# First conditioning weights in blocks of 256 columns, and two weight units side by side

### What is the reference?

```python
cond = jax.nn.silu(c)
for i in range(DEPTH):                       # DEPTH = 2
    mod = cond @ ada_w[i] + ada_b[i]         # 1024 -> 6 * 1024
    sh_m, sc_m, g_m, sh_f, sc_f, g_f = [t[:, None, :] for t in jnp.split(mod, 6, axis=-1)]
    hm = _rms(x, norm_mix[i]) * (1.0 + sc_m) + sh_m
    ...
        y = _nsa_mixer(hm, nsa_w_in[j], ...) # parts = jnp.split(h @ w_in, ...): q, k_c, v_c, k_s, v_s, k_w, v_w, gate
    ...
    x = x + g_m * y.astype(x.dtype)
    hf = _rms(x, norm_ffn[i]) * (1.0 + sc_f) + sh_f
    x = x + g_f * _swiglu(hf, ffn_w_in[i], ffn_w_out[i])
return x
```

### What does the change do?

The conditioning weights of shift and scale now come as eight transfers of all 1024 rows by 256 columns (`ada_first[:, j, seg]`), scale before shift, so that each of four blocks completes two k tiles of both vectors. `x` and the bias and gain rows come first; behind each pair of blocks follows one weight buffer that now holds two k tiles of 1024 columns, which is `U_KVC` and `U_KVS` together. TensorE works block by block: block `q`'s two k tiles through both units, with the product of block `q + 1` in between. Four k tiles add up in four row groups of a bank, and a matmul with `group_heads` sums the groups and turns the row to columns. VectorE makes the scale and shift of a block as it comes; the vectors of the rest (`vec_rows`) move to GpSimd's queue and are turned in the last block. The six conditioning chunks that stood among the slots of the first two units go behind `U_KVW` (two), behind `U_QA` (two) and into `U_CMPV` (two); the transposes of the latent keys go into `U_KVW`.

```diff
-NSA_UNITS = {KVC0: 1024, KVS0: 1536, KVW0: 2048, QA0: 0, QB0: 512}
+NSA_UNITS = {KVW0: 2048, QA0: 0, QB0: 512}
...
 PIECES = ((0, 1), (1, 1), (2, 2), (4, 2), (6, 2))
+FIRST_PIECES = ((0, 2), (2, 2), (4, 2), (6, 2))
...
+            if s < KVW0:
+                return columns(nsa_w_in[0], s, 2, 1024, D), cut(2, D)
...
-            sp.dma_start(cond_rows[:], c_in[0].rearrange("(k p) -> k p", p=P)).then_inc(cond_landed, 16)
-            for a in range(KD):
-                pair, seg = divmod(a, 2)
-                src = ada_w[0].rearrange("(k p) n -> p k n", p=P)[:, 2 * pair:2 * pair + 2,
-                                                                  seg * D:(seg + 1) * D]
-                sp.dma_start(ada_first[:, a, :].rearrange("p (k n) -> p k n", k=2),
-                             src).then_inc(first_landed[a], 16)
-                if a == 3:
-                    sp.dma_start(x[:], x_in[0].rearrange("(t p) n -> p t n", p=P)).then_inc(x_in_done, 16)
+            firsts = (c_in[0], norm_mix[0], ada_b[0, 0:D], ada_b[0, D:2 * D])
+            for n, src in enumerate(firsts):
+                sp.dma_start(first_rows[n * KD:(n + 1) * KD, :],
+                             src.rearrange("(k p) -> k p", p=P)).then_inc(cond_landed, 16)
+            sp.dma_start(x[:], x_in[0].rearrange("(t p) n -> p t n", p=P)).then_inc(x_in_done, 16)
+            for j in range(BLOCKS):
+                for seg in (1, 0):
+                    c0 = seg * D + AQ * j
+                    sp.dma_start(ada_first[:, j, seg], ada_w[0].rearrange("(k p) n -> p k n", p=P)[
+                        :, :, c0:c0 + AQ]).then_inc(first_landed[2 * j + seg], 16)
+                src, dst = weight_slot(j)
+                sp.dma_start(dst, src).then_inc(landed[j], 16)
...
-            ins = nc.gpsimd.memset(ada_bias[:], 0.0)
-            ins.then_inc(bias_zero, 1)
-            pool.wait_ge(bias_zero, 1)
-            for seg in range(EARLY):
-                issue_bias(seg)
...
-            pool.wait_ge(first_landed[KD - 3], 16)
+            pool.wait_ge(vec_ones, 1)
+            for r0, nr, c0, nc_, src in vectors:
+                pool.dma_start(vec_rows[r0:r0 + nr, c0:c0 + nc_], src).then_inc(vec_landed, 16)
+            with nc.allow_non_contiguous_dma(reason="vectors laid out over partitions"):
+                for dst, src in smalls:
+                    pool.dma_start(dst, src).then_inc(small_in, 16)
+            pool.wait_ge(bias_zero, 1)
+            pool.wait_ge(first_landed[2 * BLOCKS - 4], 16)
             for a in range(EARLY * KD, EARLY * KD + ARING):
                 issue(a)
...
-            high_to(4)
-            modulated(0, T_H0, 0)
-
-            def empty_unit(unit, s_end, dst, c0, n, sq=None):
-
-
-                high_to(s_end + 4)
+            for m, (k0, nk) in enumerate(FIRST_PIECES):
+                high_to(2 * m + 2)
+                act.wait_ge(first_scaled, m + 1)
+                scaled_high(T_H0 + m, k0, nk, scale_cols[:, 0, k0:k0 + nk], ada_cols[:, 0, k0:k0 + nk])
...
+            empty_unit(U_KVC, KVW0 - 1, proj, 1024, 512)
+            empty_unit(U_KVS, KVW0, proj, 1536, 512, sq_keys[0], 3)
...
+            def block_rows(j):
+
+                dve.wait_ge(first_summed, j + 1)
+                if j > 0:
+                    dve.wait_ge(first_turned, j)
+                nc.vector.tensor_copy(ada_rows[:, 0, :], sc[0][:, 0:AQ])
+                nc.vector.tensor_copy(ada_rows[:, 1, :], sc[1][:, 0:AQ]).then_inc(first_rowed, 1)
+
+            def block_columns(j):
+
+                dve.wait_ge(first_turned, j + 1)
+                k = slice(2 * j, 2 * j + 2)
+                nc.vector.tensor_tensor(ada_cols[:, 0, k], sc[0][:, AQ:AQ + 2], shift_bias[:, k], ALU.add)
+                link(nc.vector.tensor_tensor(scale_cols[:, 0, k], sc[1][:, AQ:AQ + 2], scale_bias[:, k], ALU.add))
+                nc.vector.tensor_tensor(scale_cols[:, 0, k], scale_cols[:, 0, k], first_cols[:, k],
+                                        ALU.mult).then_inc(first_scaled, 1)
+
+            normalise_x()
+            block_rows(0)
+            block_columns(0)
+            for m, (k0, nk) in enumerate(FIRST_PIECES):
+                low_to(2 * m + 1)
+                scaled_low(k0, nk)
+                low_to(2 * m + 2)
+                if m + 1 < BLOCKS:
+                    block_rows(m + 1)
+                    block_columns(m + 1)
+
             dve.wait_ge(vec_turned, 1)
-            nc.vector.tensor_copy(vec_cols[:], lin[3][:, 0:N_VECS]).then_inc(vec_ready, 1)
-            normalise_x()
-            ada_biases(0)
-            ada_biases(1)
-            ada_columns(0)
-            ada_columns(1)
+            nc.vector.tensor_copy(vec_cols[:], sc[0][:, AQ + 2:AQ + 2 + N_VECS]).then_inc(vec_ready, 1)
             dve.wait_ge(vec_ready, 1)
-            modulation(0, 1)
...
@@ -1291,8 +1327,7 @@
                     ALU.mult).then_inc(xn_ready, 1)
 
 
-            low_to(8)
-            dve.wait_ge(ada_summed, EARLY)
+            dve.wait_ge(first_summed, BLOCKS)
             nc.vector.memset(k_even[64:128], 0.0)
             nc.vector.memset(k_odd[0:64], 0.0)
...
-            pe.wait_ge(consts, 1)
-            pe.wait_ge(cond_landed, 16)
-            nc.tensor.transpose(lin[2][:, 0:KD], cond_rows[:], ident[0:KD, 0:KD]).then_inc(cond_turned, 1)
-            pe.wait_ge(vec_landed, 16 * len(vectors))
-            nc.tensor.transpose(lin[3][:, 0:P], vec_rows[:], ident[:]).then_inc(vec_turned, 1)
+            pe.wait_ge(ident_ready, 1)
+            pe.wait_ge(cond_landed, 16 * 4)
+            nc.tensor.transpose(lin[2][:, 0:4 * KD], first_rows[:], ident[0:4 * KD, 0:4 * KD]).then_inc(cond_turned, 1)
             pe.wait_ge(cond_ready, 1)
 
-            def first_mods_product(a):
-                pair, seg = divmod(a, 2)
-                pe.wait_ge(first_landed[a], 16)
-                for part in range(2):
-                    ins = rows_product(seg, 2 * pair + part, ada_first[:, a, part * D:(part + 1) * D])
-                if pair == KD // 2 - 1:
-                    ins.then_inc(ada_summed, 1)
-
-            for a in range(6):
-                first_mods_product(a)
+            def block_product(j):
+
+                if j > 0:
+                    pe.wait_ge(first_scaled, j)
+                for seg in (1, 0):
+                    pe.wait_ge(first_landed[2 * j + seg], 16)
+                    for kt in range(KD):
+                        g = 32 * (kt % 4)
+                        ins = nc.tensor.matmul(sc[seg][g:g + 32, 0:AQ], cond_b[:, kt, :],
+                                               ada_first[:, j, seg, kt, :], start=(kt < 4), stop=(kt >= 4))
+                ins.then_inc(first_summed, 1)
+
+            def block_turned(j):
+
+                pe.wait_ge(first_rowed, j + 1)
+                for seg in (1, 0):
+                    for h in range(2):
+                        ins = nc.tensor.matmul(sc[seg][:, AQ + h:AQ + h + 1], ada_rows[:, seg, h * P:(h + 1) * P],
+                                               group_heads[:], start=True, stop=True)
+                ins.then_inc(first_turned, 1)
+
+            def first_slot(q, unit, kts):
+
+                s = 2 * q + unit
+                pe.wait_ge(lo_ready, s + 1)
+                for j in kts:
+                    k = 2 * q + j
+                    for t, (ah, al) in enumerate(stationary(k)):
+                        ins = three(lin[2 * unit + t][:], ah, al, w_hi[:, s % RING, 512 * j:512 * j + 512],
+                                    w_lo[:, s % RING, 512 * j:512 * j + 512], k == 0, k == KD - 1)
+                return ins
+
+            block_product(0)
             x_batch(T_H0, 0)
             x_batch(T_H0, 1)
-            for a in range(6, KD):
-                first_mods_product(a)
-            ada_turned(0)
-            ada_turned(1)
+            block_turned(0)
+            for q in range(BLOCKS):
+                pe.wait_ge(st_ready, stationary_number(T_H0) + q + 1)
+                if q + 2 < BLOCKS:
+                    x_batch(T_H0, q + 2)
+                first_slot(q, 0, (0, 1)).then_inc(slot_used, 1)
+                if q + 1 < BLOCKS:
+                    block_product(q + 1)
+                    first_slot(q, 1, (0,))
+                    block_turned(q + 1)
+                else:
+                    pe.wait_ge(first_scaled, BLOCKS)
+                    pe.wait_ge(vec_landed, 16 * len(vectors))
+                    nc.tensor.transpose(sc[0][:, AQ + 2:AQ + 2 + P], vec_rows[:], ident[:]).then_inc(vec_turned, 1)
+                    first_slot(q, 1, (0,))
+                first_slot(q, 1, (1,)).then_inc(slot_used, 1)
             KT16 = [[0, 1, 2, 3], [4, 5, 6, 7], [8, 9, 10, 11], [12, 13, 14, 15]]
...
             EACH = range(4)
-            unit(U_KVC, KVC0, FOUR, 512, stationary, st_wait(T_H0, x_batch), (2, 3))
-            unit(U_KVS, KVS0, FOUR, 512, stationary, None, EACH)
-            pe.wait_ge(unit_empty_act, 1)
-            for b in range(2):
```

(117 more changed lines are left out.)

### Where does the old version spend its time?

The page is one execution under the profiler, slowest core; times in us unless marked ns, Lnnn a source line. Parts: engine busy times, 40 slices in busy tenths (PEclk is TensorE's granted clock), DMA queues, the critical chain, the costliest instruction groups (busy, mean ns, idle before and its releaser), DMA issues. The chain is left out here.

```text
span 815.3 us, 10858 instructions
## 1 busy us (share of the span) xinstructions
PE 733.5 (90%) x3957; PEld 584.9 (72%) x3957; DVE 520.4 (64%) x837; ACT 377.2 (46%) x703; POOL 259.8 (32%) x244
## 2 busy tenths in 40 slices
PE   1599999899896999999999699959996999999998
PEld 0266677688785888878888576638775888878886
DVE  0346597767656787874766887846566865555544
ACT  2153575355435544442433358565345544443431
POOL 4101221000000897969979342230001980000000
PEclk9889999999987999998999899989897999999999
DMA  9968999011022787985777447921142866555521
GB/s 345 381 216 246 307 314 352 2 53 52 2 80 91 232 273 248 287 286 184 254 278 235 127 149 241 365 72 53 53 131 77 270 220 206 179 182 168 194 104 51
DMA packets 89482, 154.02 MB, mean 189 GB/s; under 512 B 7185, under 2 KB 61022, under 8 KB 89438
## 3 DMA queue, kind: packets, MB, share of 16 engines
q1 hardware_dynamic: 74448, 110.18, 40.5%
q0 software_dynamic: 12576, 42.00, 15.4%
q10 hardware_dynamic: 2414, 1.25, 0.7%
HBM read 151.32 MB, written 1.05 MB: 187 GB/s over the span
## 5 line engine op out<-in xcount | busy, mean ns | idle before, releaser
L1038 DVE TENSOR_TENSOR w_lo<-raw,w_hi 128x1024 fp32r<-128x1024 f32 (+3 forms) x198 | 287.7, 1467 | 145.5 <-ACT w_hi L684 144.8
L684 ACT ACTIVATE w_hi<-raw 128x1024 fp32r<-128x1024 f32 (+3 forms) x198 | 201.3, 1025 | 278.3 <-PE lin L1639 256.9
L1637 PE MATMUL lin<-w_hi,st_hi 128*128 128x512 f32 (+2 forms) x568 | 231.3, 407 | 0.0
L1638 PE MATMUL lin<-w_lo,st_hi 128*128 128x512 f32 (+2 forms) x568 | 222.2, 391 | 0.0
L1639 PE MATMUL lin<-w_hi,st_lo 128*128 128x512 f32 (+2 forms) x568 | 222.1, 391 | 0.0
L1637 PEld LDWEIGHTS lin<-w_hi,st_hi 128*128 128x128 f32 x568 | 110.4, 194 | 29.4 <-issue 10.8
L1639 PEld LDWEIGHTS lin<-w_hi,st_lo 128*128 128x128 f32 x568 | 109.7, 193 | 21.8
L1638 PEld LDWEIGHTS lin<-w_lo,st_hi 128*128 128x128 f32 x568 | 110.2, 194 | 19.2 <-issue 0.5
L630 POOL TENSOR_TENSOR pool_acc<-pool_acc,ada_ring 128x1024 f32<-128x1024 f32 x40 | 112.6, 2814 | 3.3
L556 POOL DMA_DIRECT2D ada_ring<-in_ada_w_dram x80 | 45.3, 567 | 149.2 <-PE sc L1746 124.5
L621 POOL MEMSET pool_acc<- 128x1024 f32 x5 | 4.8, 967 | 208.9 <-PE lin L1639 208.9
(11 more groups left out here) (248 smaller groups left out, 923.9 us busy)
## 6 DMA issues: line engine op xcount, KB each, us to landing
raw<-in_ffn_w_in_dram SPq DMA_DIRECT2D x88, 512.0 KB, 4.8
ada_ring<-in_ada_w_dram POOLq DMA_DIRECT2D x80, 512.0 KB, 5.0
raw<-in_ffn_w_out_dram SPq DMA_DIRECT2D x22, 1024.0 KB, 5.3
raw<-in_nsa_w_in_dram SPq DMA_DIRECT2D x10, 1024.0 KB, 10.2
ada_first<-in_ada_w_dram SPq DMA_DIRECT2D x8, 1024.0 KB, 13.9
raw<-in_nsa_cmp_w_dram SPq DMA_DIRECT2D x4, 1024.0 KB, 11.1
raw<-in_nsa_w_out_dram SPq DMA_DIRECT2D x4, 1024.0 KB, 11.4
raw<-in_mla_w_out_dram SPq DMA_DIRECT2D x4, 1024.0 KB, 10.8
```

Source lines behind the costliest of these rows:

```text
L684: nc.scalar.activation(part_of(w_hi, s), raw_part(s), ACT.Copy).then_inc(hi_ready, 1)
L1038: nc.vector.tensor_tensor(part_of(w_lo, s), raw_part(s), part_of(w_hi, s).bitcast(F32), ALU.subtract).then_inc(lo_ready, 1)
L1637: nc.tensor.matmul(bank, a_h, w_h, start=first, stop=False)
L1638: nc.tensor.matmul(bank, a_h, w_l, start=False, stop=False)
```

### What were the times without the change?

| | us |
|---|---|
| median of 3 executions | 814.24 |
| lowest, highest | 813.41, 816.98 |
| profiled execution | 817.09 |
| its span on the core | 815.3 |
| TensorE busy | 733.5 (90% of the span) |
| VectorE busy | 520.4 (64%) |
| ScalarE busy | 377.2 (46%) |
| GpSimd busy | 259.8 (32%) |

### Did it help?

The kernel now needs 0.84% more time.

The changed kernel takes 822.43 us (median of 8 executions, 816.70 to 826.23) against 815.38 us of the kernel before, run beside it. The ratio is 1.0084, 95% interval [1.0055, 1.0114]: slower by 0.84%, where 809.5 us and a faster kernel had been forecast. The profiled execution has a span of 823.3 us, 8.0 more than before. So the span of a single trace says less than a ratio, and the start of a stage more than the span.

A forecast was written before the change was run, and what follows sets the result against it. Transfers were taken to bound the head, TensorE everything behind it. The third unit starts 8 us earlier; less 3 us for chunks and a half for transposes, about 4.7 us reach the end: 809.5 us, range 803 to 816.

The forecast's parts named there:

- The stream and the start: Kernel head: 14.2 MB ahead of the last conditioning block takes 35 to 43 us, 44 taken; last two k tiles start at 52.
- The 8 us from product to modulated input: Behind the last conditioning block: product, row copies, turn, scale and split need about 8 us by estimate.
- The first wait: Before the third unit: VectorE waits for turned vectors and clears three buffers before its split; TensorE waits some 6 us.
- the 8 us expected at this point: Third unit's start: about 12 us after the last conditioning block, near 64 us instead of 72.
- The step that failed: From the third unit on: about 4.7 us are left of the 8 us, and TensorE carries them to the end.
- the price of the moved work: Six conditioning chunks put off take back 6 x 0.5 = 3 us, the transposes of the latent keys another half.
- the other side: Slow 1 KB runs and a TensorE clock falling in waits start the third unit past 72 us; about 819 us; slower 0.12.
- The sums: The prediction's arithmetic: block to third unit about 12 us, about 4.7 us left, transfers 35 to 43 us.

### Why was the prediction wrong?

The change itself delivers what it is made for, and then loses more than that. With conditioning weights in blocks of 256 columns and the first two units side by side, those units end at 61.0 us instead of 72.3, an early lead of 11.3 us. The main cause of the slower time is what follows between 61 and 109 us: TensorE stands still three times, for 5.72, 3.02 and 4.02 us, 12.8 us in all, where the kernel before waited 0.6 us. The first two waits are for the low part of the third unit's weights (`w_lo`), which comes late because VectorE and ScalarE do other work first; the third is for a chunk of the later conditioning weights (`ada_ring`, three buffers that GpSimd fills in turn). The profile has these lines:

```profile
PE lin L1672 <- DVE w_lo L1049: 8.7, 2, 5.7
PE sc L1781 <- DMA ada_ring<-in_ada_w_dram: 5.1, 2, 4.0
```

Work also runs at half clock behind each wait. The third unit's first and last slot of 12 matmuls take 4.7 and 4.6 us where 3.0 is usual, and the gate unit, the one behind `U_QA`, 4.7 instead of 3.1. In the window from 65 to 70 us the granted clock was 0.50, the lower of the two levels (1.2 GHz), after 5.7 us in which TensorE did nothing, and matmuls of 512 columns began 0.43 us apart instead of 0.23. By the Trainium skill, page "TensorE: Matmul & The Clock Gate", section "Wait — 56ns, not 53.3ns?", such matmuls start 426.7 ns apart at 1.2 GHz and 215.7 ns apart at 2.4 GHz. The trace agrees at the lower clock; at the full one its 0.23 us are some 6% longer.

From the end of the two units to the start of the gate unit the kernel before took 31.8 us, the changed one 50.1. The difference of 18.3 us is 12.2 us of waits, 1.7 us for three more conditioning chunks in this stretch (twelve instead of nine, 0.57 us each), and about 4.4 us at the lower clock; 11.3 us of lead less 18.3 leave the gate unit 7.0 us late. The gate unit itself loses another 1.6 us at the lower clock. From the first attention scores on nothing more is lost (663.8 us to the end, 664.7 before).

Point by point:

- The stream and the start. The last conditioning block was expected at 44 us and landed at 45.4. The last two k tiles were expected to start at 52; they started at 55.1, as TensorE was busy with the block before and began the product only at 47.8, and the two units ended at 61.0. The 8 us from product to modulated input rested on no row; the trace has 7.3 (from 47.8 to 55.1 us). The transfers were no obstacle: 355 GB/s from 10 to 26 us and 376 from 26 to 48, with 1 KB runs for about two thirds of the bytes, then about half.
- The first wait. It was foreseen: VectorE would first wait for the turned vectors and then clear three buffers before it splits the third unit's first slot, some 6 us of idle TensorE, with the third unit at 64 us instead of 72. Measured were 5.72 us and a start at 66.7 instead of 73.7, so 7.0 of the 8 us expected at this point were there. By the Trainium skill, page "PSUM — Partial Sum Buffer", section "Engine vs sequencer instructions", the queue of VectorE is strictly first in, first out. The trace agrees: ScalarE had rounded the slots that the split needs by 59.3 us, and the split began at 65.33, right behind the third clear.
- The step that failed: that what is left at the third unit's start, 4.7 us after the price of the moved work, is carried to the end by TensorE. For all that follows this start the prediction charged 3.5 us, six conditioning chunks that were put off at 0.5 us each and the transposes of the latent keys; measured were 14.0 us up to the gate unit and 15.9 up to the first scores. The 14.0 are 6.5 us of waits, 4.4 us at the lower clock, 2.3 us for four more chunks (twelve instead of eight) and 0.85 for the transposes. The prediction looked at no wait beyond that start, and did not ask when the ring of three could refill. Two chunks were put behind the last slot of U_QA, which makes three in a row: the third could be issued only 3.6 us before it was wanted and landed after 7.6. Nor did it follow ScalarE's order: the rounding of the third unit's last slot had moved behind the latent keys' copies and the issue of eight transfers (72.6 to 80.5 us), which cost 3.02 us and the clock. Both waits for VectorE also held up the weights, whose buffers come free with its split: from 60 to 83 us the core moved 117 GB/s instead of 245. That this crowding is behind the third wait is not shown; with the clears alone moved it was as long, 3.99 us, at 199 GB/s.
- The range and the other side. The range ended at 816 us. As the way to a slower kernel, about 819 us, the prediction named slow 1 KB runs and a clock that falls in the waits, with the third unit past 72 us. The 1 KB runs moved 350 to 376 GB/s, and the third unit started at 66.7. The clock did fall, to 0.50 behind each wait, but this stood in the other side alone and not in the sum.
- The sums. The terms named between the block and the third unit, 3.5, 5.3 and 1.2 us, add up to 10.0 and not 12; the gaps between the clears and a copy make up the rest, and 11.6 were measured. 8 less 3 less a half is 4.5, not 4.7, and 14.2 MB at 326 GB/s take 44 us, not 43. Only five of the six chunks were over by 71 us in the kernel before, the sixth ran at 72.2. None of these decides the outcome.

The runs on the chip bear this out. With the three clears alone put behind the splits, the kernel took 812.6 us, 0.9947 [0.9915, 0.9978] of the kernel before, instead of 1.0084: this one edit gives back more than the whole loss. At the first attention scores its trace gains 8.9 us, which brings them to the 150.6 us of the kernel before; where the rest of its gain comes from is not shown. With the third unit's last slot alone rounded before the copies it took 818.3 us, ratio 1.0011 [0.9984, 1.0037]. With the two chunks alone moved from behind U_QA to ahead of the third unit it took 815.5 us, ratio 0.9962 [0.9933, 0.9992]. Each wait is thus a real part of the loss. The first is the longest; whether it costs more than the one behind `U_QA` the ratios don't tell, as their intervals overlap.

They don't add up. With all three edits the kernel took 813.6 us, ratio 0.9953 [0.9921, 0.9985], where 805 had been expected from the sum, no better than with the clears alone: with the unit work earlier, TensorE waits for conditioning chunks four times, 7.7 us in all. With the bytes of these chunks also cut to a quarter (three quarters of three conditioning vectors left out) it took 805.8 us, ratio 0.9874 [0.9802, 0.9947]. So behind the three waits the supply of chunks is the next limit. With the quartered chunks alone the ratio was 1.0025 [0.9991, 1.0059]: the two waits for VectorE stayed, 7.9 us together, so the bytes of the chunks are at most a part of the loss, and the wait behind U_QA stayed at 2.92 us, because it comes from the ring's depth and the landing time more than from the bytes. A deeper ring was not tried. How much of the last gain is the bytes of the chunks and how much the lighter load on all other transfers was not separated.

### What carries over to other kernels?

A lead won at the front is worth only what the work behind can take up: before pricing it, follow each helper engine's program order past the point of the change, and ask of every instruction that stood in slack time (here three clears, eight transfer issues) what now waits behind it. Work that is put off has a price beyond its own length: give it a slot each, spaced by the time its data needs to land, not several in a row on a ring no deeper than the row. And count each wait of some microseconds on TensorE with the slow work behind it, about half as much again here (some 6 us at the lower clock, the gate unit's 1.6 among them, behind 12.8 us of waits).

### What did the runs show of the hardware?

A transfer of a quarter of the bytes need not land much sooner: among the weight transfers one chunk of 128 KB on GpSimd's queue took 6.5 us to land and one of 512 KB 7.6, though the median of the light chunks around it was 3.0 us. Both landed within 0.2 us of a 1 MB weight transfer that had been issued 0.8 and 2.5 us ahead of them.
